# Linked weight couples: the last two products change places and accumulators, two recursion products move, and weight loads change order

## The chip, the cores and the metric

The kernel runs on one core of a Trainium2 chip. The metric is the device time of one execution in microseconds, lower is better. Five engines work side by side and meet at semaphores: TensorE (PE) multiplies, VectorE (DVE) and ScalarE (ACT) split weights and add up products, GpSimd (POOL) and SyncE (SP) issue transfers. Transfers run on 16 DMA engines; in the profile q1 is the queue that SP feeds and q0 the queue that POOL feeds.

## The reference

One layer of a streaming encoder for 1024 new and 64 running frames, all in float32. What takes the time is the first of its matrix products:

```python
h = rmsnorm(x, norm_g)
proj = jnp.einsum('btd,dc->btc', h, w_in)          # 1088 frames x 2048 x 10240
xa, za, v, bg, cg, zb, ga, gb = jnp.split(proj, SPLIT_IDX, axis=-1)
...                                                # pooling, short convolution, gates
x = x + jnp.einsum('btd,de->bte', merged, w_out)
return rmsnorm(x, final_norm_g), ...
```

## The kernel before

Every product is made three times over in reduced precision (weights split into a high part `hi`, made by ACT, and a rest `lo`, made by DVE), and the matrices are cut in two by two blocks so that seven block products do the work of eight (Strassen-Winograd). Such a product is called (g, q): weight column pair g, step q of 0 to 6. The first phase (H0) has 40 pairs. Pairs 8 to 37 are taken as **couples** (a, a+1) with a even. In a couple the products q = 5 and 6, and in later couples also q = 3, are not made singly: two pairs' worth of them share a second level of the recursion, the steps L0 to L6 (two pairs, 12 matmuls each) and Q0 to Q6 (one quarter, 6 matmuls each). Couples 10 to 36 have the Q steps and are called **linked**. A full product (below written as (0, q) for pair a and (1, q) for pair a+1) is 24 matmuls of 128x128 by 272 columns.

The order of a couple's 22 products is written out by hand in `LINK_TURN`; couple 8 has `FIRST_LINK_TURN`, the last, 36, `LAST_LINK_TURN`. A place in this order is a **slot**. All engines walk the slots in the same order, with a lead: in slot s, ACT and DVE first add up the product of slot s-1 (`drain`), then split the weights of slot s+3 (`split_hi`, `split_lo`), then DVE forms weight sums for slot s+4 (`weight_sum`; sums that stand elsewhere are listed in `LATER_SUMS`). Four split slots and four PSUM accumulators (`bank`, ps0 to ps3) go round.

SP walks the same slots and issues loads in program order, each behind its own waits. In the part of a couple that matters here these are three weight tiles of 512 KB for the next couple (`raw`, at the slots of `QUAD_LOADS`, each waiting until the old contents of its tile have been read) and then, at the slot of `PIECE_AT`, the streamed operand sums of 1088 KB for the next couple's L1 (`ta`, one buffer used by L1, L2 and L4 in turn, loaded by `load_pieces`). L1 is the second product of a couple. I call the stretch from the last products of a couple to L1 of the next a **seam**; there are 13 of them into couples 12 to 36. In the same stretch POOL stores two finished pairs of 1088 KB (`part<-pb`), each when its last drain is done.

The end of the last couple needs one more load: (1, 3) of couple 36 reads an operand block that Q6 before it used in another form, so SP reloads it (`ops<-kept_b`, L1160) once Q6 is done.

Of the kernel before, what the change touches and what calls it, by code (L numbers as in the profile page):

```python
# [7 lines left out]
ALU = mybir.AluOpType  # L8
# [7 lines left out]
def bass_hybrid_stream_step(nc, x_prompt, x_sample, state_pool, state_conv, norm_g, w_in, b_gate,  # L16
# [64 lines left out]
    def is_partial(g):  # L81
# [23 lines left out]
                 (0, L6), (1, 1), (1, 2), (1, 3), (1, 4))  # L105
    Q0, Q1, Q2, Q3, Q4, Q5, Q6 = range(2 * NQ, 3 * NQ)
    LINK_TURN = ((0, 0), (0, L1), (0, 1), (0, L0), (0, 2), (0, Q0), (0, Q1), (0, L2), (0, 4), (0, L3), (0, Q2), (0, Q3),
                 (1, 0), (0, Q4), (0, Q5), (0, L5), (1, 2), (0, L4), (0, Q6), (1, 1), (0, L6), (1, 4))
    FIRST_LINK_TURN = ((0, 0), (0, L1), (0, 1), (0, L0), (0, 2), (0, 3), (0, L2), (0, 4), (0, L3), (1, 0), (0, L5),
                       (1, 2), (0, L4), (1, 1), (0, L6), (1, 4))  # L110
    LAST_LINK_TURN = (*LINK_TURN, (1, 3))
    LINKS = QUADS[2:]
    QUAD_TURNS = {a: QUAD_TURN if a == QUAD0 else FIRST_LINK_TURN if a == QUAD0 + 2 else
                  LAST_LINK_TURN if a == QUADS[-1] else LINK_TURN for a in QUADS}
# [49 lines left out]
    for a in QUADS[1:]:  # L164
        s0 = BASE[a]
        if a in LINKS:
            LATER_SUMS |= {s0 + 4: [(a, 3)], s0 + 14: [(a + 1, 1)], s0 + 16: [(a + 1, 3)], s0 + 18: [(a + 1, 4)]}
        else:
            LATER_SUMS |= {s0 + 10: [(a + 1, 1)], s0 + 11: [(a + 1, 3)], s0 + 13: [(a + 1, 4)]}
    MOVED_SUMS = {e for own in LATER_SUMS.values() for e in own}  # L170

    def has_own_sum(n):
# [48 lines left out]
    for s in range(SLOT0, NS):  # L221
        g, q = pair_of(s)
        by_act = g < NC or not is_partial(g) and q in ACT_Q
        by_dve = not by_act
        if in_quad(g):
            by_act = q in (0, 1, 2, L0, L1, L2, L6)
            by_dve = q in (3, 4, L0, L2, L3, L4, L5, L6) or (g, q) == (first_of(g) + 1, 0)
        if in_late_quad(g):
            second = g == first_of(g)
            by_act = q in (0, 1, L0, L1, L2, L6) or q == 2 and not (second and is_linked(g))  # L230
            by_dve = q in (3, 4) or q >= NQ and q != L1 or \
                q == 2 and second and is_linked(g) or not second and (q == 0 or q == 1 and is_linked(g))
        if by_dve:
            nd += 1
            dve_count[s] = nd
        if by_act:
            na += 1
            act_count[s] = na
# [27 lines left out]
    with ExitStack() as ctx:  # L266
# [154 lines left out]
        def bank(s):  # L421

            g, q = pair_of(s)
            if in_quad(g):
                x = (first_of(g) - QUAD0) // 2 % 2
                if q >= 2 * NQ:
                    return 2
                if in_late_quad(g) and g != first_of(g) and q in (1, 3):
                    return 1 - x
                return {0: x, 2: x, 4: x, 1: 2, 3: 2, L0: 3, L2: 3, L4: 3, L6: 3, L1: 1 - x, L3: 1 - x, L5: 1 - x}[q]  # L430
            chain, other, third = g % 2, 1 - g % 2, 2
            if in_couple(g):
                other = third = 2 + g % 2
            if g - 1 in STARTS:
                chain = 3
            k = third if q in (1, 3) else other if q == 5 else chain
            if g < NC:
                k = (s - SLOT0) % 2
            return k
# [322 lines left out]
        for a in QUADS:  # L762
            if a == QUAD0:
                at_slots = ((1, 2 * a + 2), (6, 2 * a + 4), (9, 2 * a + 7), (11, 2 * a + 5))
            elif a not in LINKS:
                at_slots = ((4, 2 * a + 2), (9, 2 * a + 4), (10, 2 * a + 7), (12, 2 * a + 5))
            elif a + 2 in QUADS:
                at_slots = ((5, 2 * a + 2), (14, 2 * a + 4), (15, 2 * a + 7), (17, 2 * a + 5))
            else:
                at_slots = ((5, 2 * a + 2), (9, 2 * a + 5), (14, 2 * a + 4), (15, 2 * a + 6), (19, 2 * a + 7))  # L770
            for k, m in at_slots:
                QUAD_LOADS[BASE[a] + k] = (m,)

# [12 lines left out]
        PIECE_AT = {}  # L786
        for a, q in PIECES:
            if q == L1:
                PIECE_AT[BASE[a - 2] + 13 if a == QUAD0 + 2 else SLOT[a - 2, L4] + 1] = (a, q)
            else:  # L790
                PIECE_AT[SLOT[a, PIECE_STEPS[PIECE_STEPS.index(q) - 1]] + 1] = (a, q)

# [165 lines left out]
        def _(sp):  # L958
            def load_weights(m):
                if m >= 2 * NP:  # L960
                    return
                if RAW_TILE[m] == RAW_X:
                    ph = phase(m // 2)
                    if ph == H0:
                        sp.wait_ge(product_done, done_of(SLOT[QUADS[-1], L4]))
                    if ph == H1:
                        sp.wait_ge(yb_made, 2 * NG)
                    if ph in (YA, YB):
                        wait_x_split(sp, ph - 1)
                elif RAW_TILE[m] == RAW_Y:  # L970
                    sp.wait_ge(product_done, done_of(SLOT[QUADS[-1], Q1]))
                elif m >= 3:
                    before = RAW_BEFORE[m]
                    g, h = divmod(before, 2)
                    if g < NC:
                        sp.wait_ge(w_lo, 4 * g + 2 * h + 2)
                    elif h == 0:
                        sp.wait_ge(s_made, sums_of(g, 4))
                    elif in_late_quad(g):
                        if g in QUADS:  # L980
                            sp.wait_ge(s_made, sums_of(g, L4))
# [780 lines left out]
        def _(act):  # L1762
# [13 lines left out]
            def quad_drain(s):  # L1776
                g, q = AT_SLOT[s]
                a = first_of(g)
                if (g, q) in ((a, 0), (a, L1)):
                    own = a if q == 0 else a + 1  # L1780
                    act.wait_ge(pb_stored[ring(own)], stored_before[own])
                act.wait_ge(product_done, done_of(s))
                if (g, q) == (a, 1) and is_linked(a):
                    own = out_tile(a)[:, 0, TH:TOK].rearrange("p (b n) -> p b n", n=HC)
                    nc.scalar.copy(own, psum(s))
                if q == L1:
                    dst, src = quad_target(s), psum(s)
                elif q >= NQ:
                    dst, src = quad_target(s)[:, 1, :], psum(s)[:, 1, :]
                elif (g, q) == (a + 1, 0):  # L1790
                    dst, src = target(s)[:, 0, :], psum(s)[:, 0, :]
                else:
                    dst, src = target(s), psum(s)
                nc.scalar.copy(dst, src).then_inc(act_drained, 1)  # L1794
# [396 lines left out]
        def _(dve):  # L2191
# [89 lines left out]
            def late_quad_drain(s):  # L2281
# [1 line left out]
                a = first_of(g)  # L2283
                b = a + 1
                after_act = {(a, 2): (a, 1), (a, 3): (a, 2), (a, L0): (a, 0), (a, L2): (a, 0), (a, 4): (a, L2),
                             (b, 0): (a, L1), (b, 1): (b, 1), (b, 3): (b, 2), (a, L6): (b, 0), (b, 4): (a, L6)}
                after_dve = {(a, L3): (a, 4), (a, L5): (a, 4), (a, L4): (b, 0), (b, 4): (a, L4),
                             (a, Q0): (a - 1, 1), (a, Q1): (a, 2), (a, Q2): (a - 1, 1), (a, Q3): (a, Q2),
                             (a, Q4): (a, Q1), (a, Q5): (a, Q0), (a, Q6): (a, 2)}
# [5 lines left out]
                if q >= 2 * NQ:  # L2295
                    own, src = link_target(s), psum(s)
                elif q in (L0, L2, L6):
                    own, src = quad_target(s)[:, 0, :], psum(s)[:, 0, :]
                elif q >= NQ:
                    own, src = quad_target(s), psum(s)  # L2300
                elif (g, q) == (b, 0):
                    own, src = target(s)[:, 1, :], psum(s)[:, 1, :]
                elif q == 1:
                    own, src = out_tile(g)[:, 0, TH:TOK].rearrange("p (b n) -> p b n", n=HC), psum(s)
                else:
                    own, src = target(s), psum(s)
                each = nc.vector.tensor_tensor(own, own, src, ALU.add)  # L2307
                if q == 4:
                    own = out_tile(g)[:, 1, 0:TH].rearrange("p (b n) -> p b n", n=HC)
                    each = nc.vector.tensor_tensor(own, own, psum(s), ALU.add)  # L2310
                each.then_inc(dve_drained, 1)
# [677 lines left out]
```

## Time and profile before

| what | value |
|---|---|
| median of 3 runs | 2421.93 us (2421.64 to 2422.47) |
| the profiled execution | 2426.41 us, span 2424.2 us |
| mean granted TensorE clock | 0.996 |
| PE busy | 2389.3 us (99%) |
| DVE, ACT, POOL busy | 1776.4 (73%), 909.7 (38%), 120.8 us (5%) |
| mean DMA rate | 195 GB/s |

PE is busy almost without a break, so what can be won or lost is the idle time of PE, and the time in which its clock is halved. From 200 to 1000 us, where the couples lie, PE idles for some 13 us in a dozen places.

### The profile page before, as it was taken

The page shows a single profiled execution, that of the slowest core. Times are in us where ns is not written, and L with a number is a line of the kernel's source. Part 1 is how long each engine was busy: PE and PEld are TensorE (multiplying, and loading weights), DVE is VectorE, ACT ScalarE, POOL GpSimd, SP SyncE. Part 2 cuts the span into 40 slices and gives each one's busy share as a digit, 9 for nine tenths or more (in the row PEclk, how much of TensorE's full clock was granted, in tenths as well). Part 3 has the DMA queues.
Part 4 walks back from the last instruction along what each step waited for, and adds up shares of the span by engine and source line. Part 5 has one row for each costly group of instructions (what it writes and reads, how often), then busy time and mean ns, then how long its engine had stood idle before and what let it go on. Part 6 is the DMA issues. An engine that isn't in the chain of part 4 may idle for free.

```text
span 2424.2 us, 43394 instructions
## 1 busy us (share of the span) xinstructions
PE 2389.3 (99%) x17758; PEld 2326.5 (96%) x17758; DVE 1776.4 (73%) x2565; ACT 909.7 (38%) x1390; POOL 120.8 (5%) x228
## 2 busy tenths in 40 slices
PE   7999999999999999999999999999999999999998
PEld 7999999999999999999999999999999999888886
DVE  6677776878787687777868778765755887887676
ACT  7343443444443343223222222233533532533535
POOL 3010000000000000000000000000000011100000
PEclk9999999999999999999999999999999999999999
DMA  7575555464646563443443333245644768898756
GB/s 267 198 253 192 190 178 200 163 219 159 221 158 211 187 223 112 165 159 117 165 149 113 128 133 132 98 177 191 237 163 161 277 250 276 290 354 297 250 176 228
DMA packets 205349, 473.81 MB, mean 195 GB/s; under 512 B 13498, under 2 KB 115950, under 8 KB 185377
## 3 DMA queue, kind: packets, MB, share of 16 engines
q1 hardware_dynamic: 178464, 336.10, 41.4%
q0 software_dynamic: 24896, 129.69, 13.5%
q10 hardware_dynamic: 1792, 5.24, 0.6%
q8 instruction: 142, 2.33, 0.4%
q14 instruction: 55, 0.44, 0.1%
HBM read 332.25 MB, written 138.22 MB: 194 GB/s over the span
## 4 chain that ended last, share of the span: by engine, by line
PE 96%; DVE 1%; issue 1%; DMA 0%; ACT 0%; DVEq 0%; POOL 0%; ACTq 0%; POOLq 0%
PE ps L1470 72%; PE ps L1643 12%; PE ps L1535 7%; PE ps L1557 3%; PE ps L1665 1%; PE ps L1711 1%; DMA raw<-in_w_in_dram 0%; DVE ops L2447 0%; DVE pb L2307 0%; DVE lo L2198 0%; ACT ops L1856 0%; DVE out L2710 0%; PE ps L1688 0%; DVE sb L2279 0%; DVE out L2763 0%
## 5 line engine op out<-in xcount | busy, mean ns | idle before, releaser
L1470 PE MATMUL ps<-ops,hi 128*128 128x272 f32 x9280 | 1266.5, 289 | 3.6 <-issue 2.6
L1470 PEld LDWEIGHTS ps<-ops,hi 128*128 128x128 f32 x9280 | 1208.4, 189 | 4.3 <-issue 2.8
L1470 PE MATMUL ps<-ops,lo 128*128 128x272 f32 x4640 | 676.9, 288 | 0.0
L1470 PEld LDWEIGHTS ps<-ops,lo 128*128 128x128 f32 x4640 | 618.5, 188 | 0.0
L1774 ACT ACTIVATE hi<-sb 128x512 fp32r<-128x512 f32 (+1 forms) x467 | 283.4, 607 | 585.0 <-PE ps L1470 389.6
L2421 DVE TENSOR_TENSOR pb<-pb,ps 128x544 f32<-128x544 f32 x330 | 237.3, 719 | 259.6 <-PE ps L1470 259.5
L2198 DVE TENSOR_TENSOR lo<-sb,hi 128x512 fp32r<-128x512 f32 (+1 forms) x467 | 306.1, 656 | 137.9 <-ACT hi L1774 136.6
L1774 ACT ACTIVATE hi<-raw 128x512 fp32r<-128x512 f32 x264 | 166.6, 631 | 317.9 <-PE ps L1470 314.3
L2198 DVE TENSOR_TENSOR lo<-raw,hi 128x512 fp32r<-128x512 f32 x264 | 181.5, 688 | 54.9 <-ACT hi L1774 54.9
L1643 PE MATMUL ps<-ms_hi,mt 128*128 128x512 f32 x896 | 221.3, 389 | 0.0
L1643 PEld LDWEIGHTS ps<-ms_hi,mt 128*128 128x128 f32 x896 | 168.1, 188 | 34.9
L2307 DVE TENSOR_TENSOR pb<-pb,ps 128x272 f32<-128x272 f32 (+1 forms) x263 | 143.1, 544 | 23.5 <-ACT pb L1794 15.1
L2279 DVE TENSOR_TENSOR sb<-raw 128x512 f32<-128x512 f32 x183 | 125.4, 685 | 16.5 <-DMA raw<-in_w_in_dram 16.0
L1794 ACT COPY pb<-ps 128x544 f32<-128x544 f32 (+1 forms) x146 | 74.9, 513 | 163.4 <-PE ps L1470 139.1
L1643 PE MATMUL ps<-ms_lo,mt 128*128 128x512 f32 x448 | 119.7, 389 | 0.0
L1823 ACT COPY pb<-ps 128x544 f32<-128x544 f32 x88 | 54.0, 614 | 158.5 <-PE ps L1470 144.1
L2710 DVE TENSOR_TENSOR out<-out,ps 128x512 f32<-128x512 f32 x100 | 68.0, 682 | 59.4 <-PE ps L1643 59.3
L1942 ACT CAST ms_hi<-ms 128x2048 fp32r<-128x2048 f32 x32 | 61.2, 1912 | 107.4 <-DVE ms L2658 71.5
L1643 PEld LDWEIGHTS ps<-ms_lo,mt 128*128 128x128 f32 x448 | 84.1, 188 | 17.5
L1535 PE MATMUL ps<-ops,hi 128*128 128x272 f32 x512 | 74.6, 288 | 0.0
L1948 ACT CAST mt<-mt_raw 128x2048 fp32r<-128x2048 f32 x28 | 53.5, 1910 | 54.8 <-DMA mt_raw<-opq 32.6
L2668 DVE TENSOR_TENSOR ms_lo<-ms,ms_hi 128x2048 fp32r<-128x2048 f32 x32 | 73.1, 2283 | 0.0
(195 smaller groups left out, 1864.7 us busy)
## 6 DMA issues: line engine op xcount, KB each, us to landing
raw<-in_w_in_dram SPq DMA_DIRECT2D x156, 512.0 KB, 3.9
ta<-kept_p SPq DMA_DIRECT2D x45, 1088.0 KB, 5.1
pb<-part SPq DMA_DIRECT2D x39, 1088.0 KB, 6.5
part<-pb POOLq DMA_DIRECT2D x37, 1088.0 KB, 7.4
mt_raw<-opq SPq DMA_DIRECT2D x28, 1024.0 KB, 6.1
gates<-pb POOLq DMA_DIRECT2D x16, 1088.0 KB, 8.7
gate<-gates SPq DMA_DIRECT2D x32, 544.0 KB, 6.2
ms<-in_w_out_dram SPq DMA_DIRECT2D x16, 1024.0 KB, 9.6
```

The source lines that it names most:

```text
L1470: mm = nc.tensor.matmul(ps[b][:, c, 0:HC], w[:, w_slot, kt * P:(kt + 1) * P], operand[:, kt, half, c * HC:(c + 1) * HC], start=fresh and k ...
L1535: mm = nc.tensor.matmul(ps[b][:, c, 0:HC], w[:, s % R, k * P:(k + 1) * P], operand[:, kt, half, :], start=i in (0, 1, 5) and kt == 0 and w ...
L1557: mm = nc.tensor.matmul(psum(s), w[:, s % R, kt * P:(kt + 1) * P], operand[:, kt, half, :], start=i in (0, 1, 5) and kt == 0 and w is hi a ...
L1643: mm = nc.tensor.matmul(dst, mt[n % 3][:, kt, half, t * P:(t + 1) * P], own[:, kt, :], start=fresh and kt == 0 and w is ms_hi and half == ...
L1774: nc.scalar.activation(split_of(hi, n), src, ACT.Copy).then_inc(w_hi, 1)
L1794: nc.scalar.copy(dst, src).then_inc(act_drained, 1)
L2198: nc.vector.tensor_tensor(split_of(lo, n), src, f32(split_of(hi, n)), ALU.subtract).then_inc(w_lo, 1)
L2279: nc.vector.tensor_tensor(sb_of(g, q), a, b, op).then_inc(s_made, 1)
L2307: each = nc.vector.tensor_tensor(own, own, src, ALU.add)
L2421: nc.vector.tensor_tensor(target(s), target(s), psum(s), ALU.add).then_inc(dve_drained, 1)
L2668: nc.vector.tensor_tensor(ms_lo[held][:, :, :], source_of(p, e)[:, :, :], f32(ms_hi[(USES * p + e) % 3][:, :, :]), ALU.subtract).then_inc( ...
L2710: nc.vector.tensor_tensor(own, own, m_tile(p, q, t), ALU.add).then_inc(m_added, 1)
```

## The change

In linked couples, counting slots from 0 at (0, 0), the old order ends `L5 (1,2) L4 Q6 (1,1) L6 (1,4)` from slot 15 on, the new one `L4 (1,2) Q6 L5 L6 (1,4) (1,1)`. The first couple's order is changed likewise. The last couple has L5 and Q6 ahead of (1,2). (1,1) now accumulates on ps2 and not on the accumulator that the next couple's (0,0) takes. Of the two results that (1,1) and (1,4) each add to, the roles of copy (ACT) and add (DVE) are exchanged: before, ACT copied (1,1) and DVE added it once and (1,4) twice; now DVE adds (1,4) once, ACT then copies it, and DVE adds (1,1) twice. Of the three weight loads the one that waits for the sum of (1,4) goes first; the one that waits for the sum of L4 goes second and also waits for the split of L5, since L5 now comes after L4. The load of L1's operand sums still comes after all three.

```diff
     LINK_TURN = ((0, 0), (0, L1), (0, 1), (0, L0), (0, 2), (0, Q0), (0, Q1), (0, L2), (0, 4), (0, L3), (0, Q2), (0, Q3),
-                 (1, 0), (0, Q4), (0, Q5), (0, L5), (1, 2), (0, L4), (0, Q6), (1, 1), (0, L6), (1, 4))
+                 (1, 0), (0, Q4), (0, Q5), (0, L4), (1, 2), (0, Q6), (0, L5), (0, L6), (1, 4), (1, 1))
     FIRST_LINK_TURN = ((0, 0), (0, L1), (0, 1), (0, L0), (0, 2), (0, 3), (0, L2), (0, 4), (0, L3), (1, 0), (0, L5),
-                       (1, 2), (0, L4), (1, 1), (0, L6), (1, 4))
-    LAST_LINK_TURN = (*LINK_TURN, (1, 3))
+                       (0, L4), (1, 2), (0, L6), (1, 4), (1, 1))
+    LAST_LINK_TURN = (*LINK_TURN[:15], (0, L5), (0, Q6), (1, 2), (0, L4), (1, 1), (0, L6), (1, 4), (1, 3))
...
-            by_act = q in (0, 1, L0, L1, L2, L6) or q == 2 and not (second and is_linked(g))
+            by_act = q in (0, L0, L1, L2, L6) or q == 2 and not (second and is_linked(g)) or                 q == (4 if not second and is_linked(g) else 1)
...
-                if in_late_quad(g) and g != first_of(g) and q in (1, 3):
+                if in_late_quad(g) and g != first_of(g) and not is_linked(g) and q in (1, 3):
                     return 1 - x
...
-                at_slots = ((5, 2 * a + 2), (14, 2 * a + 4), (15, 2 * a + 7), (17, 2 * a + 5))
+                at_slots = ((5, 2 * a + 2), (15, 2 * a + 7), (16, 2 * a + 4), (17, 2 * a + 5))
             else:
-                at_slots = ((5, 2 * a + 2), (9, 2 * a + 5), (14, 2 * a + 4), (15, 2 * a + 6), (19, 2 * a + 7))
+                at_slots = ((5, 2 * a + 2), (9, 2 * a + 5), (15, 2 * a + 4), (16, 2 * a + 6), (20, 2 * a + 7))
...
             if q == L1:
-                PIECE_AT[BASE[a - 2] + 13 if a == QUAD0 + 2 else SLOT[a - 2, L4] + 1] = (a, q)
+                PIECE_AT[BASE[a - 2] + 13 if a == QUAD0 + 2 else SLOT[a - 2, L6]] = (a, q)
...
                             sp.wait_ge(s_made, sums_of(g, L4))
+                            sp.wait_ge(w_lo, split_of_slot(SLOT[g, L5]))
...
                 act.wait_ge(product_done, done_of(s))
+                if q == 4:
+                    act.wait_ge(dve_drained, dve_count[s])
...
-                             (b, 0): (a, L1), (b, 1): (b, 1), (b, 3): (b, 2), (a, L6): (b, 0), (b, 4): (a, L6)}
+                             (b, 0): (a, L1), (b, 1): (b, 4), (b, 3): (b, 2), (a, L6): (b, 0), (b, 4): (a, L6)}
```

On DVE, at the end of couple 20, the order before was as follows. Rows with `lo` are splits, rows with `sb` or `s3` as output are weight sums (the L2212 line makes L4's), rows with `pb` add up a product from the accumulator named last; the two sums after the first split here are those of (1,2) and (1,3), the last is that of (1,4).

```order
L2307 TENSOR_TENSOR pb1_58<-pb1_58,ps2 128x272
L2198 TENSOR_TENSOR lo_133<-raw_131,hi_132 128x512
L2279 TENSOR_TENSOR sb_134<-sb_134,raw_131 128x512
L2279 TENSOR_TENSOR s3_106<-raw_131,sb_134 128x512
L2307 TENSOR_TENSOR pb0_57<-pb0_57,ps1 128x272
L2198 TENSOR_TENSOR lo_133<-sb_134,hi_132 128x512
L2212 TENSOR_TENSOR sb_134<-raw_131 128x512
L2307 TENSOR_TENSOR pb2_59<-pb2_59,ps2 128x272
L2198 TENSOR_TENSOR lo_133<-sb_134,hi_132 128x512
L2279 TENSOR_TENSOR sb_134<-raw_131 128x512
```

At the same place DVE now has this order (the line numbers are those of the changed file, a few higher).

```order
L2215 TENSOR_TENSOR sb_134<-raw_131 128x512
L2310 TENSOR_TENSOR pb1_58<-pb1_58,ps2 128x272
L2201 TENSOR_TENSOR lo_133<-sb_134,hi_132 128x512
L2282 TENSOR_TENSOR sb_134<-sb_134,raw_131 128x512
L2282 TENSOR_TENSOR s3_106<-raw_131,sb_134 128x512
L2310 TENSOR_TENSOR pb0_57<-pb0_57,ps1 128x272
L2201 TENSOR_TENSOR lo_133<-sb_134,hi_132 128x512
L2310 TENSOR_TENSOR pb2_59<-pb2_59,ps2 128x272
L2201 TENSOR_TENSOR lo_133<-s3_106,hi_132 128x256
L2282 TENSOR_TENSOR sb_134<-raw_131 128x512
```

L4's sum moved from behind the sums of (1,2) and (1,3) to ahead of them, and the sum of (1,4) has the same work ahead of it as before, but for a smaller split (256 instead of 512 columns of Q6 instead of L4).

On SP, at the end of the last couple (36), the order was this: the load for couple 36's L4, a weight tile, two more weight tiles, one weight tile into a separate buffer (`raw_x`), then the operand block for (1,3).

```order
L1001 DMA ta_105<-kept_p 128x2176
L992 DMA raw_y_107<-in_w_in_dram 128x4x256
L992 DMA raw_131<-in_w_in_dram 128x4x256 x2
L992 DMA raw_x0_108<-in_w_in_dram 128x4x256
L1160 DMA ops_49<-kept_b 128x4x272
L1164 DMA ops_49<-kept_b 128x4x272 x2
```

Now it is this.

```order
L1002 DMA ta_105<-kept_p 128x2176
L993 DMA raw_y_107<-in_w_in_dram 128x4x256
L993 DMA raw_131<-in_w_in_dram 128x4x256 x2
L1161 DMA ops_49<-kept_b 128x4x272
L993 DMA raw_x0_108<-in_w_in_dram 128x4x256
L1165 DMA ops_49<-kept_b 128x4x272 x2
```

The operand block went ahead of the `raw_x` tile, and Q6, for which it waits, now comes before (1,2) and L4.

## Rows read from the trace of the kernel before

**Rows 1.** Waits of PE over the whole span: line, releaser, total us, times, longest.
```profile
PE ps L1535 <- issue: 6.8, 9, 1.4
PE ps L1470 <- DVE pb L2310: 0.9, 1, 0.9
```
**Rows 2.** Timeline of PE: start, length, what, idle before and who ended it.
```profile
333.09 1.25 PE L1535 MATMUL ps<-ta,hi 128*128 128x272 f32 x8 [1.42 <-issue]
...
416.60 1.94 PE L1535 MATMUL ps<-ta,hi 128*128 128x272 f32 x8 [2.42 <-DVE pb L2310]
498.81 1.24 PE L1535 MATMUL ps<-ta,hi 128*128 128x272 f32 x8 [0.51 <-issue]
...
823.83 3.97 PE L1470 MATMUL ps<-ops,hi 128*128 128x272 f32 x16 [2.64 <-issue]
```
**Rows 3.** Stretches: length, busy PE, PEld, DVE, ACT, POOL, clock, DMA share, GB/s.
```profile
823.09:829.92 6.83, 6.09 (x27) 6.12 (x28) 0.99 (x3) 0.27 (x1) 0.00 (x0) 0.50 0.73 287
416.90:420.32 3.42, 3.42 (x17) 3.42 (x16) 2.19 (x4) 1.41 (x3) 0.00 (x0) 0.50 0.02 5
```
**Rows 4.** Timeline of SP and POOL at the seam into couple 22.
```profile
482.15 5.64 SPq L992 DMA_DIRECT2D raw<-in_w_in_dram  x3
487.84 13.08 SPq L1001 DMA_DIRECT2D ta<-kept_p  x2
...
489.55 0.53 POOL L1358 DMA_DIRECT2D part<-pb  x1 [3.92 <-DVE pb L2307]
```
**Rows 5.** Transfers issued near 489 us at this seam: size, us to landing.
```profile
ta<-kept_p SPq DMA_DIRECT2D x1, 1088.0 KB, 10.9
part<-pb POOLq DMA_DIRECT2D x1, 1088.0 KB, 9.5
```
**Rows 6.** Timeline of DVE ahead of this seam.
```profile
478.15 0.43 DVE L2307 TENSOR_TENSOR pb<-pb,ps 128x272 f32<-128x272 f32 x1
...
479.10 0.68 DVE L2279 TENSOR_TENSOR sb<-sb,raw 128x512 f32<-128x512 f32 x1
479.88 0.69 DVE L2279 TENSOR_TENSOR s<-raw,sb 128x512 f32<-128x512 f32 x1
480.49 0.43 DVE L2307 TENSOR_TENSOR pb<-pb,ps 128x272 f32<-128x272 f32 x1
480.84 0.68 DVE L2198 TENSOR_TENSOR lo<-sb,hi 128x512 fp32r<-128x512 f32 x1
481.44 0.68 DVE L2212 TENSOR_TENSOR sb<-raw 128x512 f32<-128x512 f32 x1
...
482.88 0.69 DVE L2198 TENSOR_TENSOR lo<-sb,hi 128x512 fp32r<-128x512 f32 x1 [0.41 <-ACT hi L1774]
483.49 0.68 DVE L2279 TENSOR_TENSOR sb<-raw 128x512 f32<-128x512 f32 x1
...
486.71 0.69 DVE L2198 TENSOR_TENSOR lo<-raw,hi 128x512 fp32r<-128x512 f32 x1 [0.62 <-ACT hi L1774]
```
**Rows 7.** Stretches at this seam, columns as in rows 3.
```profile
483.00:485.00 2.00, 2.00 (x18) 2.00 (x18) 2.00 (x5) 0.68 (x2) 0.00 (x0) 1.00 0.76 250
485.00:486.00 1.00, 1.00 (x11) 1.00 (x10) 1.00 (x2) 0.47 (x1) 0.53 (x1) 1.00 0.61 157
486.00:490.00 4.00, 4.00 (x35) 4.00 (x34) 3.38 (x7) 1.94 (x4) 0.45 (x1) 1.00 1.02 368
```
**Rows 8.** DMA queues from 490 to 494 us: packets, MB, share of 16 engines.
```profile
q1 hardware_dynamic: 577, 1.15, 95.6%
q0 software_dynamic: 14, 0.06, 3.7%
```
**Rows 9.** Timeline of DVE in couple 8, the sum of its (1,3).
```profile
229.21 0.69 DVE L2279 TENSOR_TENSOR s<-raw,sb 128x512 f32<-128x512 f32 x1
```
**Rows 10.** Transfers issued from 813.5 to 814 us: size, us to landing.
```profile
ops<-kept_b SPq DMA_DIRECT2D x1, 544.0 KB, 10.1
```
**Rows 11.** Timeline of PE in couple 36, Q6.
```profile
812.74 0.66 PE L1557 MATMUL ps<-ops,hi 128*128 128x272 f32 x4
```

More of the change, by code:

```diff
@@ L166, in bass_hybrid_stream_step @@
         if a in LINKS:
-            LATER_SUMS |= {s0 + 4: [(a, 3)], s0 + 14: [(a + 1, 1)], s0 + 16: [(a + 1, 3)], s0 + 18: [(a + 1, 4)]}
+            LATER_SUMS |= {s0 + 4: [(a, 3)], s0 + 14: [(a + 1, 1)], SLOT[a + 1, 2]: [(a + 1, 3)], s0 + 18: [(a + 1, 4)]}
         else:
-            LATER_SUMS |= {s0 + 10: [(a + 1, 1)], s0 + 11: [(a + 1, 3)], s0 + 13: [(a + 1, 4)]}
+            LATER_SUMS |= {s0 + 10: [(a + 1, 1)], SLOT[a + 1, 2]: [(a + 1, 3)], s0 + 13: [(a + 1, 4)]}
     MOVED_SUMS = {e for own in LATER_SUMS.values() for e in own}
@@ L765, in bass_hybrid_stream_step @@
             elif a not in LINKS:
-                at_slots = ((4, 2 * a + 2), (9, 2 * a + 4), (10, 2 * a + 7), (12, 2 * a + 5))
+                at_slots = ((4, 2 * a + 2), (9, 2 * a + 4), (10, 2 * a + 7), (11, 2 * a + 5))
             elif a + 2 in QUADS:
-                at_slots = ((5, 2 * a + 2), (14, 2 * a + 4), (15, 2 * a + 7), (17, 2 * a + 5))
+                at_slots = ((5, 2 * a + 2), (15, 2 * a + 7), (16, 2 * a + 4), (17, 2 * a + 5))
             else:
-                at_slots = ((5, 2 * a + 2), (9, 2 * a + 5), (14, 2 * a + 4), (15, 2 * a + 6), (19, 2 * a + 7))
+                at_slots = ((5, 2 * a + 2), (9, 2 * a + 5), (15, 2 * a + 4), (16, 2 * a + 6), (20, 2 * a + 7))
             for k, m in at_slots:
@@ L2302, in late_quad_drain @@
                     own, src = target(s)[:, 1, :], psum(s)[:, 1, :]
-                elif q == 1:
-                    own, src = out_tile(g)[:, 0, TH:TOK].rearrange("p (b n) -> p b n", n=HC), psum(s)
+                elif (g, q) == (b, 4) and is_linked(b):
+                    own, src = out_tile(g)[:, 1, 0:TH].rearrange("p (b n) -> p b n", n=HC), psum(s)
                 else:
@@ L2307, in late_quad_drain @@
                 each = nc.vector.tensor_tensor(own, own, src, ALU.add)
-                if q == 4:
+                if q == 1:
+                    own = out_tile(g)[:, 0, TH:TOK].rearrange("p (b n) -> p b n", n=HC)
+                    each = nc.vector.tensor_tensor(own, own, psum(s), ALU.add)
+                if q == 4 and not (g == b and is_linked(b)):
                     own = out_tile(g)[:, 1, 0:TH].rearrange("p (b n) -> p b n", n=HC)
```

## The prediction

> **What bounds the kernel now.** I read the waits of PE first. PE is busy 99% of the span, and its matmuls, the same before and after the change, can't be made shorter by another order; only its idle time can go. Between 200 and 1000 us nine waits put down to "issue" stand ahead of the first matmul of a product that reads the streamed sums `ta`, 6.8 us in all [rows 1]. The timeline shows that each is at L1 of a linked couple: 1.42 us at its longest, 0.51 us at the seam into couple 22 [rows 2]. "Issue" means that no engine's instruction ended the wait, so I looked for a transfer. The load of `ta` is issued at 487.84 and takes 10.9 us [rows 4, 5], so it lands at 498.7, and L1 starts at 498.81. It would have started at 498.30 without the wait. So at a seam PE waits for `ta` alone, by 6.8 us over the 12 undisturbed seams, 0.57 us each (three show no wait that is listed). The thirteenth, at 416.60, waited 2.42 us for DVE [rows 2], and the clock was at 0.50 (1.2 GHz) in the 3.42 us behind it, in which PE was busy throughout [rows 3]: 2.4 + 1.7 = 4.1 us. The profiled execution took 2426.41 us, 4.5 us over the median, about this much; I take it for an incident of this execution and make my sums from the median, 2421.93.
>
> The largest other wait is 2.64 us ahead of (1, 3) of couple 36 [rows 2]. Its operand block is issued at the end of Q6, 812.74 + 0.9 [rows 11], and takes 10.1 us [rows 10], which gives 823.7; PE resumes at 823.83. Around it the clock is at 0.50 for 6.83 us, with PE busy for 6.09 of them [rows 3], so half of 6.09, 3.0 us, is lost as well: 5.6 us in all. Last, 0.9 us are waited in couple 8 for DVE [rows 1].
>
> **The last couple.** Q6 moves ahead of (1, 2) and L4, 24 and 12 matmuls. At the pace of the trace (35 matmuls begun or ended in 4.00 us [rows 7], about 0.125 us each) that is 3.0 + 1.5 = 4.5 us earlier, so it ends near 809.1. SP first issues two weight tiles, which are ready near 809 to 810 us since they wait for sums on DVE that come within 1 us of where they came before. The block then goes out near 810, some 3.5 us earlier and ahead of `raw_x`. Even with its 10.1 us it lands at 820.1, and PE needs it at 823.83 - 2.64 = 821.2. I take the wait and the low clock behind it as gone: -5.6 us. Bounds: -5.6 and 0 (if the block is slowed by the store that starts then by more than 1 us, part stays; 2.64 less 1.1 is already too short a wait for the clock to fall, by the 1.42 us wait that cost none).
>
> **Couple 8.** DVE's double add of (0, 4), which PE waits for, had two sums of 0.69 us each ahead of it, the later at 229.21 [rows 9]; now one, L4's. The wait shrinks by 0.6 to 0.9 us: -0.7.
>
> **The seams: accumulators and roles.** L1 needs the accumulator of (1, 4), which now ends one full product (3.0 us) earlier, and (0, 0) no longer shares one with (1, 1). In the profile only the seam at 416.60 waited for such an add, so this is worth nothing in an ordinary execution; 0 to -4 us in one with an incident. The new wait of ACT for DVE's add of (1, 4) holds back its split for (0, 1) of the next couple, which PE needs 7.5 us after (1, 4) ends; the add, the copy and the split are some 0.7 us each, so it is covered. Adds and copies are as many as before, with the same shapes: 0. The other moved splits are ready in time by the same count, the tightest being the high part for (1, 2), some 0.7 us ahead of PE.
>
> **The seams: the load of L1's sums.** This is the term that decides. DVE works without a break up to the sums that release the weight tiles, so I moved its rows [rows 6]. Before, L4's sum at 481.44 released the first tile at 482.15 [rows 4], the sum of (1, 4), 483.49 + 0.68, the second at 484.2, L6's split, 486.71 + 0.69, the third at 487.4; `ta` follows at 487.84. Now L4's sum goes ahead of the drain at 478.15, and its own split can come 1.44 us after its start (481.44 to 482.88, through ACT): 478.15 + 1.44 = 479.6. From there at the spacings of the rows: split 0.61, the sum of (1, 2) 0.78, that of (1, 3) 0.61, a drain 0.35, a split 0.61, a drain 0.35, Q6's short split 0.34. The sum of (1, 4) then starts at 483.2 and ends at 483.9. So the first tile is released at 483.95, 1.8 us later than before; the second, behind one more drain and L5's split, at 484.9, 0.7 us later; the third, behind L4's drain and L6's split, at 486.15; and `ta` at 486.55, both 1.3 us earlier. The two stores of POOL stay where they are, the second at 489.55 [rows 4], since their last drains come no sooner.
>
> Is it the issue that counts, or the traffic ahead of it? From 486 on the DMA engines are full (share 1.02), while between 483 and 486 they were not: 0.76 of two, 0.61 of one us, 0.9 us idle, of which 0.5 is the start of the first tile [rows 7]. All of it, three tiles, a store, `ta` and the second store, is the same number of bytes as before. It now starts 1.8 us later, without the gap of about 0.4, so it ends 1.8 - 0.4 = 1.4 us later. `ta` is last in SP's queue, and before it landed 0.3 us ahead of the second store (489.55 + 9.5 [rows 4, 5]), that is with the end of all the traffic. So I expect it not sooner but later, by 1.4 us if it again lands with the store, less if the extra lead over the store (2.9 instead of 1.7 us) helps. From 490 to 494 us SP's queue had 95.6% of the engines and the store, issued at 489.55, only 3.7% [rows 8], which says that what was queued first is mostly served first; then three tiles, one store and `ta` have to pass, and their sum is shifted too, by about 1.0. I take 1.2 us. Ends for the range: -0.6 (no wait left) and +1.8 (the start of the first tile alone).
>
> The Trainium skill ("DMA: Bandwidth & Descriptors", section "Queues, rings and completion order") says that each DMA engine goes round between the queues that have work, packet by packet. By that, `ta` would share to the end with the store and be 1.4 us later, 18 us over 13 seams instead of 15.6; the row from 490 to 494 us doesn't show such sharing for a store already issued.
>
> So 13 seams x 1.2 = +15.6 us. Waits become 1.8 us on average, and the longest, 1.42 before, 2.6: above the 2.42 us after which the clock fell. One more fall costs 1.7 us as in the row behind 416.60: +1.7.
>
> **Sum.** 2421.9 + 15.6 + 1.7 - 5.6 - 0.7 = 2432.9, say 2433 us, 0.46% slower.
>
> **The rivals.** *The earlier issue wins.* If `ta` still takes 10.9 us from its issue, it lands at 486.55 + 10.9 = 497.5, ahead of the 498.3 at which PE wants it. All seam waits go: 2421.9 - 6.8 - 5.6 - 0.7 = 2408.8. For it: most of the 10.9 us is queueing, and a larger lead over the second store could keep that store out of the way. Against it: two of the three weight tiles ahead of it in the same queue now go out later. It is decided by whether the flight stays under 11.7 us. 25%.
>
> *The two shifts cancel.* `ta` lands within 0.5 us of where it did. Then 2421.9 - 6.3 = 2415.6, up to 2422 with 0.5 us more at each seam. For it: on the engines served first, work ahead of `ta` may shift by less than I reckon. 18%.
>
> *The clock falls at most seams.* Waits of 1.8 us lie between 1.42 (no fall) and 2.42 us (fall) [rows 2, 3]; nothing in the trace says where between. Seven to 13 falls at 1.7 to 3.0 us each add 12 to 39 us: 2445 to 2470. 12%.
>
> My forecast has the other 45%, with its own range of 2425 to 2441.
>
> **How the numbers follow.** A measurement of this kernel can tell about 0.2% (5 us) from no change. Faster (under 2417.1): the first rival and a part of the second, 0.30. Same: the rest of the second and the low end of mine, 0.19. Slower: 0.51. The range leaves about one in ten out at each end: 2408 to 2447.
>
> **What would show it.** In the new profile the wait ahead of (1, 3) of couple 36 should be gone, and no clock of 0.50 stand near 823. The wait in couple 8 should be under 0.3 us. At each seam: the first `raw` issue some 1.8 us nearer to L1 than before, the three within 2.3 us of each other instead of 5.3, `ta` 0.4 us behind the third, and its landing 11.5 to 13.5 us after its issue; PE's waits at L1 sum to some 20 us. I'm wrong if `ta` lands under 11.7 us after its issue, or if DVE gets to the sum of (1, 4) before 483 on this scale, for then the tiles go out earlier than I moved them.

## The result and the profile after

The changed kernel takes 2445.98 us (median of 6 runs, 2440.53 to 2449.2) where the kernel before takes 2421.78 us on the same chip: ratio 1.0094, 95% interval 1.0079 to 1.011. It is slower by 24 us. I had forecast 2433 us, slower by 11: the direction was right, the size less than half. The profiled execution took 2445.22 us. One of seven executions with quartered stores below (11891.76 us) and one of 16 of the kernel before that four runs are compared with (3908.53 us) ran far from all others and are left out.

The waits of PE between 200 and 870 us, which answer to [rows 1] (engine and line, who ended the wait, total us, times, longest):

```profile
PE ps L1536 <- DMA ta<-kept_p: 11.3, 7, 2.0
PE ps L1536 <- ACT hi L1775: 5.9, 3, 2.2
PE ps L1536 <- ACT pb L1797: 5.8, 3, 2.0
PE ps L1471 <- issue: 2.8, 1, 2.8
```

L1536 is the line of the L products; L1, at which PE waits here, reads `ta`. All 13 seams now wait, 23.0 us in all. Before, nine of the 12 undisturbed seams waited, 6.8 us in all. Couple 8's wait of 0.9 us is gone, and the last row is the wait ahead of (1, 3) of couple 36, which stayed. The timeline of PE has the places:

```profile
334.23 1.25 PE L1536 MATMUL ps<-ta,hi 128*128 128x272 f32 x8 [1.90 <-DMA ta<-kept_p]
...
503.27 1.24 PE L1536 MATMUL ps<-ta,hi 128*128 128x272 f32 x8 [1.70 <-DMA ta<-kept_p]
...
629.22 1.33 PE L1536 MATMUL ps<-ta,hi 128*128 128x272 f32 x8 [1.86 <-ACT hi L1775]
672.92 1.24 PE L1536 MATMUL ps<-ta,hi 128*128 128x272 f32 x8 [2.02 <-DMA ta<-kept_p]
...
842.60 3.97 PE L1471 MATMUL ps<-ops,hi 128*128 128x272 f32 x16 [2.77 <-issue]
```

Six seams name ACT, but that is only what ended last by the profile. At 629.22 the load of `ta`, issued at 615.58, took 13.4 us and landed at 629.0. At each of the 13 seams PE starts 0.25 us behind that landing, whomever the profile names, so all 23.0 us are waits for `ta`. In the kernel before it was 0.09 us at the 12 undisturbed seams.

The seam into couple 22, as in [rows 4, 5] (timelines of SP and POOL, then the loads issued from 489.5 us with their us to landing):

```profile
487.20 2.55 SPq L993 DMA_DIRECT2D raw<-in_w_in_dram  x3
489.80 15.59 SPq L1002 DMA_DIRECT2D ta<-kept_p  x2
```
```profile
488.09 0.53 POOL L1359 DMA_DIRECT2D part<-pb  x1 [36.38 <-DVE pb L2310]
492.88 0.53 POOL L1359 DMA_DIRECT2D part<-pb  x1 [4.26 <-DVE pb L2310]
```
```profile
ta<-kept_p SPq DMA_DIRECT2D x1, 1088.0 KB, 13.2
```

The three issues take 2.6 us from the start of the first to the end of the last where they took 5.6, `ta` goes out right behind them, and it needs 13.2 us, not 10.9. The clock (columns as in [rows 3]):

```profile
377.60:381.01 3.41, 3.41 (x18) 3.41 (x17) 3.18 (x6) 1.45 (x3) 0.00 (x0) 0.50 0.51 158
630.20:633.61 3.41, 3.41 (x18) 3.41 (x17) 3.19 (x6) 1.45 (x3) 0.00 (x0) 0.50 0.33 66
715.50:718.91 3.41, 3.41 (x17) 3.41 (x17) 3.31 (x6) 1.14 (x4) 0.00 (x0) 0.51 0.02 5
759.90:763.31 3.41, 3.41 (x17) 3.41 (x16) 3.18 (x6) 1.45 (x3) 0.00 (x0) 0.50 0.29 64
841.83:848.66 6.83, 6.06 (x27) 6.09 (x28) 0.87 (x3) 0.24 (x1) 0.00 (x0) 0.50 0.85 323
```

Four seams are followed by 3.41 us at 0.50 (1.2 GHz) with PE busy throughout, 1.7 us lost at each. The end of couple 36 looks as before, 2.77 us of waiting and 3.0 us lost to the clock.

So the account against the 2421.93 us of before, which leaves out its disturbed seam at 416.60, is: seams 23.0 - 6.8 = +16.2, clock 4 x 1.7 = +6.8, end 5.8 - 5.6 = +0.2, couple 8 -0.9. That makes +22.3 of the 23.3 us by which the profiled execution is longer.

### The profile page after: what moved, and what is told of

Read it like the earlier page. It is cut to its first block, busy times and chain, and to the rows that moved or that the text cites. A ratio compares the mean times of both kernels' runs of the same rounds, so it can differ in the third digit from the quotient of the medians.

```text
span 2443.1 us, 43437 instructions
## 1 busy us (share of the span) xinstructions
PE 2396.5 (98%) x17758; PEld 2333.5 (96%) x17758; DVE 1776.5 (73%) x2565; ACT 904.1 (37%) x1390; POOL 121.3 (5%) x228
## 3 DMA queue, kind: packets, MB, share of 16 engines
q0 software_dynamic: 24896, 129.69, 13.6%
## 4 chain that ended last, share of the span: by engine, by line
PE 92%; DMA 5%; DVE 1%; issue 1%; ACT 1%; POOL 0%; DVEq 0%; ACTq 0%; POOLq 0%; SPq 0%
PE ps L1471 68%; PE ps L1644 12%; PE ps L1536 6%; DMA ta<-kept_p 4%; PE ps L1558 3%; PE ps L1666 1%; PE ps L1712 1%; DMA raw<-in_w_in_dram 1%; PE ps L1689 1%; ACT hi L1775 0%; DVE pb L2310 0%; PE ps L1487 0%; DMA xn<-in_x_prompt_dram 0%; DVE lo L2201 0%; PE ps L1687 0%
## 5 line engine op out<-in xcount | busy, mean ns | idle before, releaser
L1797 ACT COPY pb<-ps 128x272 f32<-128x272 f32 (+1 forms) x146 | 74.1, 508 | 89.0 <-PE ps L1471 57.3
L1536 PE MATMUL ps<-ta,hi 128*128 128x272 f32 x360 | 54.2, 293 | 23.0 <-DMA ta<-kept_p 11.3
L1536 PE MATMUL ps<-ops,hi 128*128 128x272 f32 x512 | 74.7, 288 | 0.0
```

Of the source, the lines that this page charges most:

```text
L1536: mm = nc.tensor.matmul(ps[b][:, c, 0:HC], w[:, s % R, k * P:(k + 1) * P], operand[:, kt, half, :], start=i in (0, 1, 5) and kt == 0 and w ...
```

## The experiments

My theory (theory 1 below) was that `ta` lands late because of the traffic ahead of it and beside it: three tiles, which now start later and close together, and two stores. Ratios are to the kernel before, measured on the same chip; for the changed kernel it is 1.0094.

**One part alone: the order of the tile loads,** in the kernel before.

```diff
-                at_slots = ((5, 2 * a + 2), (14, 2 * a + 4), (15, 2 * a + 7), (17, 2 * a + 5))
+                at_slots = ((5, 2 * a + 2), (15, 2 * a + 7), (16, 2 * a + 4), (17, 2 * a + 5))
```

> The kernel before, with one part of the change alone: of the three weight loads at a seam the one that waits for the sum of (1, 4) goes first, the one that waits for L4's sum second. Products, accumulators and roles are as before. Theory 1 (what counts is when the traffic of the seam begins): the first tile goes out 2.05 us later (484.2 in place of 482.15), and of the 0.9 us in which the engines idled some 0.5 are saved, so ta lands 1.5 us later although it is issued when it was: 13 x 1.5 = 20 us more of waiting, and up to four falls of the clock: 2441 to 2449. Rival (the issue of ta counts, or the loss comes from the exchange of accumulators and roles): ta is still issued behind the third tile at 487.8 and nothing changes: 2421 to 2425.

Measured: 2461.62 us, ratio 1.016 (1.0142 to 1.0179), more than the whole change costs. Waits of PE in its trace:

```profile
PE ps L1535 <- DVE pb L2310: 29.3, 11, 3.9
PE ps L1535 <- issue: 4.6, 2, 2.5
```

33.9 us at the seams, 2.6 each. In the transfers of this trace `ta` takes 11.8 to 13.4 us, and from its landing to PE's start it is another 0.1 to 1.1 us, 0.6 on average (0.25 in the changed kernel): with the old accumulators PE also waits for DVE's add of (1, 4). So theory 1 holds for 2.0 of the 2.6 us. That the new accumulators save part of the rest once the tiles come late is argued from this wait; no run has them alone with late tiles. The time is beyond the 2441 to 2449 us expected because the clock stands at 0.50 behind nine of the 13 seams, where I had allowed four.

**The rest of the change alone:** products and tile loads in their old places, only (1, 1) last, its accumulator and the exchanged roles kept (with the changed orders of couples 8 and 36).

```diff
-                 (1, 0), (0, Q4), (0, Q5), (0, L4), (1, 2), (0, Q6), (0, L5), (0, L6), (1, 4), (1, 1))
+                 (1, 0), (0, Q4), (0, Q5), (0, L5), (1, 2), (0, L4), (0, Q6), (0, L6), (1, 4), (1, 1))
...
-                at_slots = ((5, 2 * a + 2), (15, 2 * a + 7), (16, 2 * a + 4), (17, 2 * a + 5))
+                at_slots = ((5, 2 * a + 2), (14, 2 * a + 4), (15, 2 * a + 7), (17, 2 * a + 5))
...
-                PIECE_AT[BASE[a - 2] + 13 if a == QUAD0 + 2 else SLOT[a - 2, L6]] = (a, q)
+                PIECE_AT[BASE[a - 2] + 13 if a == QUAD0 + 2 else SLOT[a - 2, L4] + 1] = (a, q)
```

> The changed kernel with L4, L5 and Q6 back in their old places, and with them the old order and slots of the weight loads; what stays of the change is that (1, 1) comes last, its accumulator, the exchanged roles of copy and add, and the order of the last couple. Theory 1 (the lengthening of the seams comes from the tiles alone, which the moved products release later; accumulators and roles cost nothing): the first tile goes out 5 us ahead of the third again, ta lands as in the kernel before, 0.6 us of waiting at a seam: 2420 to 2425. Rival (the exchanged roles cost the seams their time, through the adds of (1, 1) and (1, 4) that come later): waits at L1 stay above 1.2 us each: 2436 to 2447.

Measured: 2422.43 us, ratio 0.9994 (0.9985 to 1.0003), the time of before. The tiles go out over 4.3 us, and the waits at L1 are 4.2 us in all (`ta` 3.3, ACT 0.9). Another row, 13 waits of 0.34 us for DVE at another place, 4.4 us in all, takes back what that and couple 8 (-0.9 us) save. So the roles and accumulators cost nothing that the time shows; the loss is in the moved products and the tile loads.

**The tiles in the old order, products still moved.**

```diff
-                at_slots = ((5, 2 * a + 2), (15, 2 * a + 7), (16, 2 * a + 4), (17, 2 * a + 5))
+                at_slots = ((5, 2 * a + 2), (15, 2 * a + 4), (16, 2 * a + 7), (17, 2 * a + 5))
```

> The changed kernel, with the first two weight tiles of a seam in the order of the kernel before (the one that waits for L4's sum, and now for L5's split, first); products stay moved. Theory 1 (the release of the tiles counts, not their order; ta is behind both either way): the first tile goes out at 488.2 in place of 487.2, ta lands where it does or up to 0.5 us later: 2444 to 2454. Rival (the order of the tiles was at fault, since (0, 0) wants this tile first): the splits and the copies behind it come earlier and the waits at L1 shrink by 1 us each: 2430 to 2436.

Measured: 2470.25 us, ratio 1.0203 (1.0186 to 1.022), beyond what theory 1 gave. Waits at L1 add up to 37.6 us, 2.9 each: 1.1 us more per seam than in the changed kernel, for a first tile that goes out 1.0 us later, behind the first store. The direction is theory 1's (release, not order, counts). But the trace has another difference too: `ta` itself goes out later, on average 10.5 us ahead of the time at which PE wants it and not 11.6, and then flies 13.2 us against 13.1. So what was lost at L1 is about what `ta`'s issue lost; why SP issues it later the runs don't show. The rest of the time is the clock, at 0.50 behind 12 of the 13 seams and not four.

**`ta` ahead of all three tiles.**

```diff
+                if s in PIECE_AT:
+                    load_pieces(*PIECE_AT[s])
                 if s in QUAD_LOADS:
...
-                if s in PIECE_AT:
-                    load_pieces(*PIECE_AT[s])
...
-                PIECE_AT[BASE[a - 2] + 13 if a == QUAD0 + 2 else SLOT[a - 2, L6]] = (a, q)
+                PIECE_AT[BASE[a - 2] + 13 if a == QUAD0 + 2 else SLOT[a - 2, L4]] = (a, q)
```

> The changed kernel, with the load of L1's operand sums (ta) issued as soon as L4 has read the buffer, ahead of the three weight tiles and not behind them. Theory 1 (ta is late because three weight tiles and two stores share the DMA engines with it; the tiles themselves have time to spare): at the seam into couple 22 ta is issued near 486, where the DMA engines are idle, and lands in 5 to 6 us, some 10 us before PE wants it. The 23.0 us of waits at L1 and the four falls of the clock behind them (4 x 1.7 us) go: 2446 - 23.0 - 6.8 = 2416 (2414 to 2420). Rival (the seam as a whole lacks DMA time, whatever goes first): the third tile now lands 3 us later than the 497.7 of now, its split comes late, and the wait only moves from L1 to a product behind it: 2440 to 2447.

Measured: 2492.63 us, ratio 1.0283 (1.0263 to 1.0304). My theory fell in one half: `ta` lands in 5.0 to 6.5 us and PE no longer waits for it at L1, but the tiles had no time to spare. Waits of PE, and ACT's timeline at the seam into couple 24:

```profile
PE ps L1471 <- ACT hi L1775: 43.4, 13, 4.3
```
```profile
524.97 0.63 ACT L1775 ACTIVATE hi<-raw 128x512 fp32r<-128x512 f32 x1 [11.07 <-DMA raw<-in_w_in_dram]
```

PE stands at (0, 0), 3.3 us a seam, because ACT splits the second tile for it as soon as that has landed. In the changed kernel the same split begins at 496.09, 0.08 us behind the landing. So the tiles' landing is a second path to the seam, little shorter than `ta`'s, and I had not followed it.

**`ta` between the second and the third tile.**

```diff
+                if s in PIECE_AT:
+                    load_pieces(*PIECE_AT[s])
                 if s in QUAD_LOADS:
...
-                if s in PIECE_AT:
-                    load_pieces(*PIECE_AT[s])
...
-                PIECE_AT[BASE[a - 2] + 13 if a == QUAD0 + 2 else SLOT[a - 2, L6]] = (a, q)
+                PIECE_AT[BASE[a - 2] + 13 if a == QUAD0 + 2 else BASE[a - 2] + 17] = (a, q)
```

> The changed kernel, with ta issued between the second and the third weight tile (in the run with ta first it was the second tile, which (0, 0) of the next couple needs, that came too late). Theory 1 (each queue is a line, and ta is late by the third tile ahead of it too): ta lands 1.3 to 1.6 us earlier and the waits at L1 fall to a few tenths: 2446 - 20 - 6.8 = 2420 (2418 to 2426), if the third tile has 3 us to spare. Rival (the seam lacks DMA time for all of it): the third tile, landed 1.7 us before DVE's sum needs it now, lands 3 us later, DVE stands still, and PE waits some 1 to 2 us behind L1 in place of L1 itself: 2435 to 2450.

Measured: 2501.46 us, ratio 1.0327 (1.0314 to 1.0341), the slowest of all. PE's waits and DVE's timeline at one seam:

```profile
PE ps L1536 <- ACT pb L1797: 58.6, 13, 5.3
```
```profile
527.75 0.69 DVE L2282 TENSOR_TENSOR sb<-raw 128x512 f32<-128x512 f32 x1 [4.11 <-DMA raw<-in_w_in_dram]
528.36 0.71 DVE L2310 TENSOR_TENSOR pb<-pb,ps 128x544 f32<-128x544 f32 x1
```

The sum that reads the third tile stands ahead of the add of (1, 4) on DVE, ACT's copy waits for that add (the wait which the change brought in), and L1 needs the accumulator that the copy frees. The rival was right, and worse than I put it: 4.5 us a seam. The seam lacks DMA time, and whichever load goes later is waited for.

**Smaller packets for the stores,** at the changed kernel: four transfers of a quarter row each.

```diff
-            k = 0 if is_kept(g) else {H0: 1, YA: 1, YB: 3}[ph]
+            k = 0 if is_kept(g) else 4 if in_quad(g) and ph == H0 else {H0: 1, YA: 1, YB: 3}[ph]
...
-                    pool.dma_start(part[j], out_tile(g)[:, :, :].rearrange("p c t -> p (c t)")).then_inc(pb_stored[k], 16)
+                    own = out_tile(g)[:, :, :].rearrange("p c t -> p (c t)")
+                    n = 4 if in_quad(g) else 1
+                    for i in range(n):
+                        cols = slice(2 * TOK * i // n, 2 * TOK * (i + 1) // n)
+                        pool.dma_start(part[j, :, cols], own[:, cols]).then_inc(pb_stored[k], 16)
```

> The changed kernel, with each store of a couple's finished pair issued as four transfers of a quarter row, in packets of 2176 bytes and not 8704; bytes and places are the same. Theory 1a (each DMA engine serves the queues in turn, packet by packet, so the store of large packets keeps the weight tiles of 1024-byte packets waiting and takes half of the engines from ta): the stores' share falls to about a fifth beside ta and two thirds beside the tiles, ta lands 2 us or more earlier, and most of the 23.0 us of waits and of the 6.8 us of the clock go: 2417 to 2428. Rival (transfers are served in the order in which they were issued, whatever their packets; ta is late by its place behind three tiles and a store): ta still lands with the last store, 2443 to 2449.

Measured: 2436.5 us (median of six executions, 2428.02 to 2444.26), ratio 1.0051 (1.0029 to 1.0074), between the two. The stores went out in packets of 4352 bytes, not 2176. At six seams `ta` still takes 13 us or more, one time in the longest flight of all, 15.2 us, whose end shows in the stretches from 630 us:

```profile
630.00:631.00 1.00, 0.62 (x6) 0.40 (x4) 0.01 (x1) 0.00 (x0) 0.00 (x0) 1.00 0.20 79
631.00:632.00 1.00, 0.00 (x0) 0.00 (x0) 0.61 (x2) 0.00 (x0) 0.00 (x0) 1.00 0.06 26
632.00:633.00 1.00, 0.00 (x0) 0.00 (x0) 0.71 (x2) 0.20 (x1) 0.00 (x0) 1.00 0.06 26
```

A share of 0.06 is one engine of 16: fifteen were done, and PE stood 3.49 us for the last one. The run doesn't settle how much the packets' size is worth.

At the end of couple 36 it shows more, though it wasn't made for that. The operand block of (1, 3), issued at 830.90, is there after 10.3 us, not the 13.6 of the changed kernel, and PE works through to (1, 3) without a break:

```profile
ops<-kept_b SPq DMA_DIRECT2D x1, 544.0 KB, 10.3
```
```profile
836.61 1.61 POOL L1363 DMA_DIRECT2D part<-pb  x3 [2.51 <-issue]
```
```profile
836.00:850.00 14.00, 14.00 (x113) 14.00 (x113) 7.61 (x13) 4.47 (x8) 3.75 (x7) 1.00 1.05 407
```

Only the stores differ. Three of the four parts of the second one go out 5.7 us behind the block, where the changed kernel's store goes out whole 2.7 us behind it. So the stores decide how late the block lands; whether by their packets or by this delay isn't separated.

**The second store held back** until `ta` has landed, at the changed kernel.

```diff
                     whole_pair(g)
+                    if g in LINKS and g + 2 in LINKS:
+                        pool.wait_ge(ta_landed, 16 * PIECES.index((g + 2, L1)) + 16)
```

> The changed kernel, in which POOL holds the second store of a seam until ta has landed; bytes and everything else are the same. Theory 1 (ta and the second store share the engines packet by packet, and a share of ta's flight is the store's): ta lands about 2.5 us earlier, near 500.5 at the seam into couple 22, before PE wants it at 501.6; the 23.0 us of waits at L1 and most of the 6.8 us of the clock go. The store then lands near 506, at about the time at which ACT wants its buffer for the copy of L1, which may cost a few tenths: 2416 to 2424. Rival (ta's landing is set by the three tiles and the first store ahead of it): ta lands no more than 0.5 us earlier, 2438 to 2447.

Measured: 2430.93 us, ratio 1.0035 (1.0022 to 1.0048). `ta` takes 9.8 to 11.1 us at the seams, 2.5 us less on average, as theory 1 said, and no longer holds PE; the four falls of the clock at the seams are gone too. The time is above the 2416 to 2424 us expected by what is left of PE's waits at the seams, the second path:

```profile
PE ps L1473 <- DVE pb L2315: 9.5, 13, 0.8
PE ps L1538 <- ACT pb L1799: 4.0, 9, 0.7
```

**The same, and the end, in the kernel before.** The edit is the last one, and for couple 36:

```diff
+                    if g == QUADS[-1]:
+                        pool.wait_ge(b01_third_landed, 16)
```

> The kernel before, in which POOL holds the second store of a seam until ta has landed, and the second store of couple 36 until the operand block for (1, 3) has. Theory 1: at the seams ta lands 1 to 3 us earlier and the 6.8 us of waits there go; at the end the block lands by 821.2, and the wait of 2.64 us with the 3.0 us of the low clock goes: 2422 - 6.8 - 5.6 = 2410 (2408 to 2414). Rival (what is gained by ta is given back by the held store, whose buffer ACT wants for L1's copy): no wait at L1, but new waits behind it: 2420 to 2432.

Measured: 2408.7 us, ratio 0.9944 (0.9931 to 0.9957), the fastest of all, and what theory 1 said to 1.3 us. All waits of PE from 200 to 900 us (the first is that of couple 8, which the kernel before has), and POOL's timeline:

```profile
PE ps L1474 <- DVE pb L2314: 0.9, 1, 0.9
PE ps L1474 <- issue: 0.6, 1, 0.6
```
```profile
489.01 0.53 POOL L1362 DMA_DIRECT2D part<-pb  x1 [11.03 <-DMA ta<-kept_p]
```

No seam waits any more: `ta` lands in 7.8 to 9.2 us, 1.1 to 2.5 us before PE starts on it. The held store has the engines to itself (5.1 us instead of 9.5) and nobody waits for it.

**The end of couple 36.** First with its old order in the changed kernel:

```diff
-    LAST_LINK_TURN = (*LINK_TURN[:15], (0, L5), (0, Q6), (1, 2), (0, L4), (1, 1), (0, L6), (1, 4), (1, 3))
+    LAST_LINK_TURN = (*LINK_TURN[:15], (0, L5), (1, 2), (0, L4), (0, Q6), (1, 1), (0, L6), (1, 4), (1, 3))
...
-                at_slots = ((5, 2 * a + 2), (9, 2 * a + 5), (15, 2 * a + 4), (16, 2 * a + 6), (20, 2 * a + 7))
+                at_slots = ((5, 2 * a + 2), (9, 2 * a + 5), (14, 2 * a + 4), (15, 2 * a + 6), (19, 2 * a + 7))
```

> The changed kernel, with the last couple's order and its weight loads put back ((1, 2) and L4 ahead of Q6). Theory 1 (the landing of the operand block is set by the two stores that share the engines with it, and its earlier issue bought nothing): the wait ahead of (1, 3) stays at 2.6 to 2.8 us, and the time at 2446 within 1 us. Rival (the earlier issue did gain the forecast 5.6 us somewhere, and something else at the end took it back): undoing it shows as another wait or costs up to 5.6 us: 2449 to 2452.

Measured: 2447.2 us, ratio 1.0094 (1.0076 to 1.0113), the wait 2.9 us. The block takes 10.3 us again, but goes out later by as much as it gains. The order of couple 36 is worth nothing as it is, as far as times with such an interval can tell. Then with the operand block ahead of the two tiles:

```diff
+                if s == SLOT[QUADS[-1], L5]:
+                    sp.wait_ge(product_done, done_of(SLOT[QUADS[-1], Q6]))
+                    sp.dma_start(f32(b01(2)), kept_b[2]).then_inc(b01_third_landed, 16)
                 if s in QUAD_LOADS:
...
-                if s == SLOT[QUADS[-1], Q6] + 1:
-                    sp.wait_ge(product_done, done_of(SLOT[QUADS[-1], Q6]))
-                    sp.dma_start(f32(b01(2)), kept_b[2]).then_inc(b01_third_landed, 16)
```

> The changed kernel, with the operand block of (1, 3) of couple 36 issued ahead of the two weight tiles that went out 1.0 and 0.4 us before it; nothing else is changed. Theory 1 (the block was late by the tiles ahead of it and by the two stores that took the engines when its turn came): it goes out near 827.9 and lands before the stores have begun, by 833; the wait of 2.8 us and the clock of 0.50 go: 2446 - 2.8 - 3.4 = 2440 (2437 to 2443). Rival (the stores hold it up wherever it stands): it lands after 839.8 still, the wait is over 1 us, 2444 to 2448.

Measured: 2441.98 us, ratio 1.0088 (1.007 to 1.0106). The time alone doesn't tell 4 us from none, but the trace does. The block's transfer, and the stretch that holds (1, 3):

```profile
ops<-kept_b SPq DMA_DIRECT2D x1, 544.0 KB, 4.4
```
```profile
836.00:850.00 14.00, 14.00 (x114) 14.00 (x113) 7.79 (x14) 4.47 (x8) 0.53 (x1) 1.00 1.04 390
```

4.4 us in place of 13.6, PE busy without a break and the clock at 1.00: the wait is gone.

**Three repairs together:** the store held, the tiles in the old order, the block first, all as in the diffs above.

> The changed kernel with three repairs: the second store of a seam held until ta has landed, the first two tiles in the old order, and the operand block of couple 36 ahead of its two tiles. Theory 1 (with the store held, what is left at a seam, 0.3 us at L1 for ACT's copy and 0.75 us behind it for DVE's add, comes from the tile for (0, 0) being second; and the end goes as in the run with the block alone): 2431 - 13.5 - 6 = 2411 (2408 to 2415), level with the held kernel before. Rival (the other tile, which L1's sum needs, is then the late one): waits of about 1 us at L1 for ACT's split, 2422 to 2430.

Measured: 2428.01 us, ratio 1.002 (1.001 to 1.003). The rival was nearer. At the seam into couple 22 L1's sum on DVE now waits 0.75 us for its tile, and waits of PE of 0.2 to 0.8 us remain, 11 us in all for DVE and ACT, beside one of 1.5 us for `ta`. These three repairs don't bring the changed order to the level of the held kernel before (2408.7). The trace suggests why: its three tiles go out within 1.2 us of each other at nine of the 13 seams, the first some 3 us later than in the kernel before. No run shows that no other repair would do.

## Why the prediction was right and wrong

**The seams: right, and to size, in part by luck.** Forecast 1.2 us more for each, 15.6 in all; measured 16.2. The tiles moved as worked out (first to third within 2.2 us, `ta` 0.4 behind), and flights of 12.3 to 13.5 us stand where 11.5 to 13.5 were forecast. But `ta`'s landing moved by some 1.0 us, not 1.2. The rest is that PE starts 0.25 us behind the landing and not 0.09, some 2 us over 13 seams. The run with the exchanged roles alone has the same 0.25, so this comes with the roles or the accumulators, which I had put at 0.

What I gave for the landing was partly wrong, too. I read [rows 8] as "what was queued first is mostly served first". In the changed kernel, with `ta` issued at 489.80 and the store at 492.88, the queues stand like this from 498 to 500 and from 498 to 501 us (packets, MB, share of the engines):

```profile
q0 software_dynamic: 49, 0.43, 50.2%
q1 hardware_dynamic: 48, 0.42, 49.5%
```
```profile
q0 software_dynamic: 82, 0.71, 56.0%
q1 hardware_dynamic: 71, 0.55, 43.4%
```

Of packets of the same 8704 bytes the two queues are served one for one, and the later store is not behind `ta`. The rule that I had set beside it as a variant, that an engine goes round between the queues packet by packet (the Trainium skill, "DMA: Bandwidth & Descriptors", section "Queues, rings and completion order"), agrees with the rows from 498 to 500 us. The store's 3.7% in [rows 8] only meant that it had not begun: what q0 moved there was the end of the first store, and from 492 to 494 us of the kernel before q0 has no row at all:

```profile
q1 hardware_dynamic: 129, 0.59, 99.3%
```

Holding the store shows what the sharing costs: 2.5 us of `ta`'s flight.

**The clock: mis-sized.** The term "one more fall costs 1.7 us" assumed that a wait has to be longer than 2.42 us. There were four falls at the seams, behind waits of 1.85, 1.86, 2.15 and 2.01 us: 6.8 us. My rival of seven to 13 falls was too many. Four is the count of the profiled execution: over the six, the mean granted clock goes from 0.997 in the shortest (2440.53 us) to 0.993 in the longest (2449.2), so the number of falls is hardly the same in each.

**The end: the step that failed** is "Even with its 10.1 us it lands at 820.1". The block did go out 10.9 us ahead of PE's need (828.94 against 839.83; I had worked out 11.2), but took 13.6 us:

```profile
828.94 0.53 SPq L1161 DMA_DIRECT2D ops<-kept_b  x1
```
```profile
829.42 0.53 POOL L1359 DMA_DIRECT2D part<-pb  x1 [36.93 <-DVE pb L2310]
831.60 0.53 POOL L1359 DMA_DIRECT2D part<-pb  x1 [1.65 <-ACT pb L1797]
```
```profile
q0 software_dynamic: 255, 2.06, 81.7%
q1 hardware_dynamic: 417, 0.44, 20.9%
```

The last two rows are the queues from 834 to 840 us. Of the last couple's products only Q6 moved forward (L5 was ahead of (1, 2) already). That also made pair 36 whole earlier, so its store now follows the first by 2.2 us in place of 4.5, and from 834 to 840 the two have over four fifths of the engines, just when the block's turn comes behind two tiles. In six traces with this order, the block behind the tiles and the stores whole and not held at the end, the block takes 13.4 to 13.9 us; in the three with the old order 9.7 to 10.3. I moved the load and left the store where it was; I had named this bound ("if the block is slowed by the store") and gave it no weight. The run with the block first removes the wait, so does the run with quartered stores, and the run with the store held in the kernel before leaves 0.6 us of it.

**Couple 8 and the roles: right.** The wait there went (-0.9, forecast -0.7), and the exchange cost nothing in the time (ratio 0.9994), though it has costs of its own: the 0.16 us by which PE starts later behind a landing, and 0.34 us a couple for DVE in the run with it alone. That the new accumulators are worth "nothing in an ordinary execution" holds for the kernel before, perhaps not for late tiles: with the load order alone PE started 0.6 us behind `ta`'s landing.

Forecast with the measured falls and end, 2421.9 + 15.6 + 6.8 + 0.2 - 0.7 = 2443.8: the two mis-sized terms are the whole gap but 2 us.

## What to carry to other kernels

Several loads and stores that meet at one seam are one budget: ask when the whole of it may begin and which transfer isn't urgent, and hold that one back. Here two waits on POOL won 0.56%, and every reordering of the urgent loads at the seams lost. When a product moves, follow what its end releases on all queues, the stores too: a store that becomes ready earlier can take the engines from the load that the move was to help.

## What the runs showed of the hardware

A store in rows of 8704 bytes pushes aside loads in rows of 1024. From 491 to 494 us in the changed kernel, with tiles queued on q1 and the first store on q0:

```profile
q0 software_dynamic: 107, 0.93, 84.5%
q1 hardware_dynamic: 164, 0.17, 16.7%
```

The length of a wait doesn't decide alone whether the clock falls. Behind waits of 1.85 and 1.86 us it fell, behind 1.90, 2.01 and 2.02 us in the same execution it stayed at 1.00. In the run with the exchanged roles alone it even stayed there behind 3.02 us:

```profile
823.87:830.70 6.83, 6.83 (x54) 6.83 (x55) 1.92 (x3) 1.11 (x2) 0.53 (x1) 1.00 0.87 342
```

What decides it stays open. Also open is why one DMA engine of 16 can lag the others by several us, as in the run with quartered stores.
